# A decoder step on one core: the sampled queries' first half of scores and its masking placed between the delta rule's and the mLSTM's step of a round

**Profiler page.** How to read it: one execution, slowest core, us unless ns; L and a number is a source line. 1 busy time by engine, 2 the same in 40 slices (tenths; PEclk the granted TensorE clock), 3 DMA queues, 4 the chain that set the end, 5 groups by cost and what they waited for, 6 DMA issues and landing times.

```text
span 3591.8 us, 50830 instructions
## 1 busy us (share of the span) xinstructions
PE 3323.7 (93%) x20214; PEld 2461.1 (69%) x20214; DVE 1562.8 (44%) x3834; ACT 640.4 (18%) x1528; POOL 271.9 (8%) x364
## 2 busy tenths in 40 slices
PE   9999989999999999996878768988899999999998
PEld 5555566666567777674656544444688998999998
DVE  3455513213313323316545467733465455244333
ACT  1000011001011001012224246620121112111111
POOL 3000100000000000000011110000032420000000
PEclk9999999999999999997787779999999999999999
DMA  8676454332334332436253331031055775456776
GB/s 248 207 227 209 161 134 112 97 102 70 102 121 136 96 100 80 120 119 104 66 158 112 117 102 56 7 132 30 30 167 172 246 238 169 132 184 203 234 237 193
DMA packets 616677, 496.52 MB, mean 138 GB/s; under 512 B 84804, under 2 KB 579772, under 8 KB 606844
## 3 DMA queue, kind: packets, MB, share of 16 engines
q1 hardware_dynamic: 590156, 400.06, 38.0%
q0 software_dynamic: 9216, 67.11, 5.7%
q10 hardware_dynamic: 17072, 26.11, 2.1%
HBM read 427.68 MB, written 70.73 MB: 139 GB/s over the span
## 4 chain that ended last, share of the span: by engine, by line
PE 83%; DVE 9%; issue 2%; DMA 2%; ACT 2%; SPq 1%; DVEq 0%; ACTq 0%
PE psum L4489 22%; PE psum L413 18%; PE psum L423 9%; PE psum L444 7%; PE psum L453 3%; PE psum L3808 3%; PE psum L1440 2%; DVE arena L3663 1%; PE psum L3572 1%; PE psum L3582 1%; PE psum L3561 1%; PE psum L3966 1%; PE psum L2755 1%; PE psum L4081 1%; PE psum L2746 1%
## 5 line engine op out<-in xcount | busy, mean ns | idle before, releaser
L4489 PE MATMUL psum<-arena 128*128 128x192 f32 (+1 forms) x5544 | 878.4, 320 | 23.9 <-DVE arena L4627 11.3
L4489 PEld LDWEIGHTS psum<-arena 128*128 128x128 f32 x5544 | 859.8, 191 | 42.2 <-DVE arena L4627 20.5
L413 PE MATMUL psum<-arena 128*128 128x384 f32 (+1 forms) x2112 | 670.7, 475 | 17.3 <-DMA arena<-in_rw_a 8.4
L413 PEld LDWEIGHTS psum<-arena 128*128 128x128 f32 x2112 | 398.7, 192 | 253.1 <-issue 17.9
L423 PE MATMUL psum<-arena 128*128 128x384 f32 (+1 forms) x1056 | 330.9, 472 | 0.0
L423 PEld LDWEIGHTS psum<-arena 128*128 128x128 f32 x1056 | 199.3, 191 | 118.2 <-issue 2.4
L444 PE MATMUL psum<-arena 128*128 128x384 f32 (+3 forms) x816 | 264.1, 481 | 10.0 <-DVE arena L561 10.0
L444 PEld LDWEIGHTS psum<-arena 128*128 128x128 f32 (+1 forms) x816 | 151.2, 189 | 106.8 <-issue 24.6
L4627 DVE SCALAR_TENSOR_TENSOR arena<-psum,arena 128x192 f32<-128x192 f32 (+1 forms) x336 | 113.9, 345 | 163.3 <-PE psum L4489 161.6
L3808 PE MATMUL psum<-arena 128*128 128x384 f32 (+1 forms) x384 | 127.6, 491 | 7.4 <-issue 7.4
L453 PE MATMUL psum<-arena 128*128 128x264 f32 (+3 forms) x576 | 130.7, 387 | 0.0
(11 more groups left out here) (593 smaller groups left out, 3598.7 us busy)
## 6 DMA issues: line engine op xcount, KB each, us to landing
arena<-in_ffa_up SPq DMA_DIRECT2D x132, 512.0 KB, 5.3
arena<-in_ffb_up SPq DMA_DIRECT2D x88, 512.0 KB, 4.3
arena<-in_ffa_down SPq DMA_DIRECT2D x48, 704.0 KB, 4.5
arena<-ws SPq DMA_DIRECT2D x44, 768.0 KB, 6.5
arena<-in_w_in SPq DMA_DIRECT2D x27, 1024.0 KB, 5.9
arena<-in_ffb_down SPq DMA_DIRECT2D x48, 384.0 KB, 3.4
ws<-arena SPq DMA_DIRECT2D x22, 768.0 KB, 5.7
arena<-ws SPq DMA_DIRECT2D x24, 576.0 KB, 5.3
```

The source lines that it names most:

```text
L413: ins = mm(b[:, 0:n], w[:, g, k], hC[:, k, 0:n], start=(k == 0), stop=(k == KD - 1))
L4489: ins = pe.eng.matmul(out, left[:, k], right[:, k], start=(first and k == 0), stop=(k == n - 1), skip_group_check=True)
```

**Timings so far.**

| | before |
|---|---|
| median of 3 runs | 3586.94 us |
| the profiled execution's own time / its span | 3593.6 us / 3591.8 us |
| mean granted TensorE clock | 0.949 |
| TensorE matmul busy | 3323.7 us (93%) |
| VectorE busy | 1562.8 us (44%) |
| ScalarE busy | 640.4 us (18%) |
| first and last scores matmul of the samples (line 2755) | 1728.3 and 2080.2 us |
| TensorE / VectorE busy in 1730 to 1780 us | 40.45 / 29.39 of 50 us |
| TensorE / VectorE busy in 1980 to 2030 us | 44.83 / 23.65 of 50 us |

**Computes.**

```python
p_rw, p_ml, p_nsa = split(rms(x) @ w_in)
# RWKV7, token by token: S = S*w + (S @ -kk)(kk*a)^T + v k^T
# mLSTM, chunk by chunk: C = dec*C + sum(wg * v k^T)
# NSA of a sample: 8 selected blocks of the past, and a window of 512
s = einsum('btgrd,btgkld->btgrkl', q, kb) * dh ** -0.5      # selected
p = masked_softmax(s, mask);  o_s = einsum('btgrn,btgnd->btgrd', p, vb)
s = einsum('btgrd,bsgd->btgrs', q, kv[:, :, 0]) * dh ** -0.5 # window
p = masked_softmax(s, mask);  o_w = einsum('btgrs,bsgd->btgrd', p, v)
```

**Change tried.** The first half's matmuls leave the samples' lane and become a lane of their own between the delta rule's and the mLSTM's on TensorE; the first half's masking does the same on VectorE. Second halves, exponentials, transposes and values stay where they are. ScalarE, GpSimd and SyncE keep their programs.

```diff
+        SA_LEAD = 3 + SA_FIRST
...
+        def scores_pe(pe, turned, v, half):
+            u, c = SA_UNITS[v]
+            rs = pe.ring(sa_scores)
+            pe.wait_ge(bank_read_a, turned[v])
+            pe.wait_ge(rs.read, rs.freed())
+            b = rs.next()
+            for x in range(2):
+                ins = pe.eng.matmul(b[64 * x:64 * x + 64], QB[:, 2 * u + x], sKT[2 * x + half], start=True, stop=True, skip_group_check=True)
+            ins.then_inc(rs.full, 1)
+
+        def sa_first_pe(pe, turned):
+            for _ in range(SA_LEAD):
+                yield
+            for r in range(SA_FIRST, SA_ROUNDS):
+                for v, s in sa_active(r):
+                    if s == 2:
+                        scores_pe(pe, turned, v, 0)
+                yield
+
+        def sa_first_dve(v_):
+            for _ in range(SA_LEAD):
+                yield
+            for r in range(SA_FIRST, SA_ROUNDS):
+                for v, s in sa_active(r):
+                    if s == 2:
+                        rs = v_.ring(sa_scores)
+                        v_.wait_ge(rs.full, v_.due(rs.full))
+                        masked_dve(v_, rs.next(), v, 0, 512, WINM if SA_UNITS[v][1] == 4 else SELM, True).then_inc(rs.read, 1)
+                        v_.done(rs.read)
+                        v_.wait_ge(rs.read, rs.n)
+                yield
...
                 stage = {s: v for v, s in sa_active(r)}
-                if 2 in stage:
-                    scores(stage[2], 0)
                 if 4 in stage:
                     values(stage[4], 0)
...
-                if 2 in stage:
-                    v = stage[2]
-                    masked(full(rs), v, 0, 512, WINM if SA_UNITS[v][1] == 4 else SELM, True, rs)
                 if 4 in stage:
                     taken(stage[4], 0)
...
-            for _ in weave(lane(pe, 2, rw_begin_pe, ...), lane(pe, 2, ml_begin_pe, ...), chain(idle(3), sa_pe(pe)), ...):
+            for _ in weave(lane(pe, 2, rw_begin_pe, ...), sa_first_pe(pe, turned_keys), lane(pe, 2, ml_begin_pe, ...), chain(idle(3), sa_pe(pe, turned_keys)), ...):
...
-            for _ in weave(lane(v, 2, rw_begin, ...), lane(v, 2, ml_begin_dve, ...), chain(idle(3), sa_dve(v)), ...):
+            for _ in weave(lane(v, 2, rw_begin, ...), sa_first_dve(v), lane(v, 2, ml_begin_dve, ...), chain(idle(3), sa_dve(v)), ...):
```

More of the change, by code:

```diff
@@ L2671, in sa_gp, with masked_dve, sa_pe @@
             yield
-        def sa_pe(pe):
+        def scores_pe(pe, turned, v, half):
[27 more added lines that the diff above has]
+                yield
+        def masked_dve(v_, b, v, at, n, mask, first):
+            u, c = SA_UNITS[v]
+            w = saW[:, u % 2, c, 0:1]
+            return v_.eng.tensor_tensor_reduce(out=saS[:, at:at + n], in0=b[:, 0:n], in1=mask, scale=negs[:, 0:1],
+                                               scalar=(3e38 if first else w), op0=ALU.add, op1=ALU.min, accum_out=w)
+        def sa_pe(pe, turned):
             mm, turn = pe.eng.matmul, pe.eng.transpose
-            rt, rs, rv = pe.ring(sa_keys), pe.ring(sa_scores), pe.ring(lane_v)
-            turned = {}
+            rt, rv = pe.ring(sa_keys), pe.ring(lane_v)
             def bank(ring):
@@ L2748, in keys @@
                 turned[v] = rt.n
[L2750 to L2756, removed]
             def new_scores(v):
@@ L2805, in sa_pe @@
                     if SA_UNITS[stage[2]][1] < 4:
-                        scores(stage[2], 1)
+                        scores_pe(pe, turned, stage[2], 1)
                     if SA_UNITS[stage[2]][1] >= 3:
@@ L3035, in masked @@
             def masked(b, v, at, n, mask, first, ring):
[L3036 to L3039, removed]
+                read(masked_dve(v_, b, v, at, n, mask, first), ring)
             def taken(v, x):
@@ L4779, in _ @@
                     pass
-            for _ in weave(lane(pe, 2, rw_begin_pe, rw_make_pe, rw_chain_pe), lane(pe, 2, ml_begin_pe, ml_make_pe, ml_chain_pe), chain(idle(3), sa_pe(pe)), chain(idle(NSA_FIRST + NSA_LOADS), nsa_pe(pe))):
+            turned_keys = {}
+            for _ in weave(lane(pe, 2, rw_begin_pe, rw_make_pe, rw_chain_pe), sa_first_pe(pe, turned_keys), lane(pe, 2, ml_begin_pe, ml_make_pe, ml_chain_pe), chain(idle(3), sa_pe(pe, turned_keys)), chain(idle(NSA_FIRST + NSA_LOADS), nsa_pe(pe))):
                 pass
@@ L4812, in _ @@
                     pass
-            for _ in weave(lane(v, 2, rw_begin, rw_make_dve, rw_chain_dve), lane(v, 2, ml_begin_dve, ml_make_dve, ml_chain_dve), chain(idle(3), sa_dve(v)), chain(idle(NSA_FIRST + NSA_LOADS), nsa_dve(v))):
+            for _ in weave(lane(v, 2, rw_begin, rw_make_dve, rw_chain_dve), sa_first_dve(v), lane(v, 2, ml_begin_dve, ml_make_dve, ml_chain_dve), chain(idle(3), sa_dve(v)), chain(idle(NSA_FIRST + NSA_LOADS), nsa_dve(v))):
                 pass
```

**Predicted.** TensorE was taken to bound the kernel over the whole span, with only waits at the one scores bank to save. About 3 us in sum, mainly the first unit's, gave 3587 - 3 = 3584 us, range 3573 to 3596 us.

**Effect.** Change in run time: -0.21%.

The changed kernel took 3583.5 us (median of 20 runs), the kernel before 3589.76 us (20 runs beside them). The ratio is 0.9979, with a 95% interval of 0.9971 to 0.9988: 7.5 us less (3589.76 x 0.0021), between 4.3 and 10.4; the two medians differ by 6.3 us. One of the 20 executions of the kernel before took 3991.77 us, 11% above the others, and the ratio leaves it out. The difference is clear of noise and far inside 2%.

The account below looks back on a forecast made before the run.

Parts of the forecast that it names:

- 3584 us: Whole kernel: the forecast time, 3587 us less about 3 us saved in the samples' stage, called not measurable against 5 us run differences.
- Only about five of twenty units are touched: Samples' stage: the new place differs only while the mLSTM's lane runs; units start every second round, so about five are touched.
- The first unit gives 4.4 - 0.8 = 3.6 us at most, say 3: First unit's scores: TensorE's 4.37 us idle before the second half goes, less the mLSTM step's cost; 3.6 us at most.
- Masking ahead of the mLSTM's step costs that step 0.8 us: VectorE, first unit: masking first delays the mLSTM's step about 0.8 us and frees the bank some 3 us earlier.
- The other four units give 0 to 2 us: Other four touched units: TensorE has other work between halves or the delta rule delays VectorE; together 0 to 2 us.
- VectorE waits for scores ahead of the mLSTM's step, and each round loses 2 us: Five rounds: TensorE waits for the delayed mLSTM step, about 2 us lost each, 3597 us; no chance of its own given.

**Why the prediction was right on place and sign, and too low on size.**

**The main cause.** In one round, VectorE masked the first half of the first unit's scores only after its mLSTM step, and the one scores bank stayed full meanwhile. TensorE sat idle for 4.37 us and then ran the next matmuls at half clock. With both first-half steps ahead of the mLSTM's, the second half started 3.1 us after TensorE's last group ahead of the moved instructions, in all four profiles of the three kernels built so; in the five profiles with the masking at its old place and no filler it was 7.5 to 10.3 us. From that group to the mLSTM's sample state the changed kernel took 76.4 and 76.5 us in place of 82.0 us, 5.6 of the 7.5 us measured. The profile of before spent a further 1.0 us ahead of that group, which is no work of the change. Moving this one unit alone gave a ratio of 0.9972 (0.9957 to 0.9986); moving only the matmuls of all units and not the masking gave 0.9994 (0.998 to 1.0007), with the idle time and the slow clock unchanged; moving only the first unit's masking cut the idle time to 1.08 us (ratio 0.9994, 0.9979 to 1.001).

**"3584 us."** The changed kernel took 3583.5 us, and that this is within 1 us is luck. The forecast took 3 us off a median of three runs, 3587; twenty runs put the kernel before at 3589.76, and the change took off 7.5 us. With twenty runs on each side the difference was also measurable, which the forecast had denied.

**"Only about five of twenty units are touched."** No run speaks against it. With only units 6 to 20 moved the kernel took 0.9998 (0.9986 to 1.0011) of the time before.

**"The first unit gives 4.4 - 0.8 = 3.6 us at most, say 3."** This step failed: it is the term of the sum that was mis-sized. TensorE reached the second half 4.4 us earlier, with nothing to take off, and was 6.2 us ahead when the transposes behind it had ended. It gave part of that back one step later: the second masking still stood behind the mLSTM's step, and TensorE's transposes of the weights waited 2.16 us (1.04 us in a second profile) for the exponential behind that masking. After the first two units 4.4 us were left. Moving the first unit alone saved 5 us at the least by its interval. Two things were left out of the 4.4 us:

- The clock. Behind the idle stretch the second half and the transposes after it ran at 1.2 GHz, 1.97 us each; without it they took 1.08 and 1.09 us. The forecast had the row with 1.97 us beside one with 1.08 us for the same operation, and used only the wait. Filler matmuls put into the wait, with nothing else changed, brought back 1.08 and 1.09 us: 1.8 us that do not need the wait gone. The Trainium skill (TensorE: Matmul & The Clock Gate, section "HAM oscillation — how this bites in real kernels") tells of waits after which the next burst of matmuls starts at the slow clock; the trace agrees, with 1.97 us behind a wait of 4.37 us against 1.08 us without one. The length of the wait alone does not tell the clock: the same transposes of the weights took 1.09 us behind 2.16 us of idle in the changed kernel and 1.97 us behind 2.14 us with only the first unit moved.
- The spread of the wait. The profile of before was read as if each execution waited 4.37 us. In the profiles of five kernels whose first masking stood at its old place and which had no filler, TensorE idled 4.3, 4.4, 4.9, 5.1 and 7.2 us there. VectorE's mLSTM step waits for a load from DRAM, which came 4.56 us late in the longest case, and the masking behind it waited along. In the profile of before the load was not the cause, for ScalarE's step that waits for the same load ran at 1727.22 us, 3.6 us ahead of VectorE's:

```profile
1727.22 0.31 ACT L2185 ACTIVATE arena<-arena 128x128 f32<-128x128 f32 x1
```

There VectorE took up the mLSTM's products 1.46 us after their end (1728.34 to 1729.80), and in the profile with 5.1 us of idle it waited 3.35 us for them without a named releaser; what held it is not shown.

**"Masking ahead of the mLSTM's step costs that step 0.8 us."** The masking itself cost nothing: in the changed kernel it ran from 1727.93 us while TensorE was still at the mLSTM's products, and VectorE took those up at 1728.95, 0.27 us after the masking. What costs is TensorE's first half (1.08 us), now ahead of the products. VectorE took them up 3.1 us after TensorE's last common group in the changed kernel, against 2.0 us in two profiles with the first unit at its old place in which nothing unnamed held it up, and 3.6 us in that of before, with its unexplained 1.46 us. So about 1.0 us is the price, and it did not lengthen TensorE's path to the second half.

**"The other four units give 0 to 2 us."** Open. The stretch with the third and the fourth unit got 1.2 us shorter, which is within what single profiles differ by. With units 2 to 5 alone moved the ratio was 0.9994 (0.9982 to 1.0005), which allows 0 to 2 us; with units 2 to 20 moved, a change that should do the same, it was 0.9978 (0.9964 to 0.9991), which does not. Both intervals hold only 3 to 6 us.

**The rival "VectorE waits for scores ahead of the mLSTM's step, and each round loses 2 us"** did not come about. The wait exists and was 1.05 us in the first unit, at a time at which the mLSTM's products were not there yet. Over the stage VectorE's waits for scores were 32.6 us, against 34.6 us before.

**Still open.** How the 7.5 us split. The first unit alone gave 0.9972, the first two 0.9986 (0.9973 to 0.9998), the rest 0.9978 and 0.9994, and all together 0.9978 to 0.9979. The intervals are 4 to 5 us wide on each side. That the first unit gives 5 us or more rests on one interval of seven executions; that it carries most is not shown by a difference between two of these kernels, nor by the stretches. In the profile with the first unit alone moved the stretch to the mLSTM's sample state took 86.2 us, with the first two 85.8 us, and in that of before 86.3 us; only the two profiles of the whole change had 79.7 us. With the first unit alone the gain was lost again in the next round, by the wait for the exponential, the slow clock behind it, and 2.38 us on VectorE without a named releaser. Why the clock fell there, and not behind the same wait in the changed kernel, was not found.

**What to carry to other kernels.**

Where two engines pass work through one buffer, look at what the reader has in its queue ahead of the read: a read behind a step that waits for a load holds the buffer for as long as the load takes, and moving the read, not the producer, frees it. Then look at the next buffer on the way: here the second half's read stayed behind that step, and part of the gain was lost waiting for it. When a wait of TensorE is priced, add what the matmuls behind it lose to the slow clock, which the same operation's two durations show. And a wait in one profile is one draw: where it hangs on a DMA, look at it in several profiles before its size goes into a sum.

**What the runs showed of the hardware.**

- Behind idle stretches of 4.3 to 7.2 us the scores' matmuls (two, four records, 128x512) took 1.97 us, 1.2 GHz; behind idle stretches of 1.08 us and 2.66 us they took 1.08 us, 2.4 GHz. The low clock costs 1.8 us over two such groups. Near 2 us it went both ways: the transposes of the weights took 1.09 us behind 2.16 us of idle in one profile and 1.97 us behind 2.14 us in another.
- The clock also differed between profiles ahead of any changed instruction: a group of matmuls took 1.97 us in the profile of before and 1.15 us in the first of after, and with it the point from which stretches were counted shifted by 1.0 us.
- The same load from DRAM came up to 4.6 us late in one profile and 6.9 us in another, and in the others in time or 0.7 to 3.0 us late (by VectorE's wait ahead of the mLSTM's step), with kernels that issue it in the same order. The profiles' stretches differ by as much, so that of changes of 0.1 to 0.2% only medians of some ten runs can speak, and even those left the split open.
